# Regrouping the norm and transpose front end of a hybrid decoder block on eight cores

**Trace summary.** How to read it: one execution, slowest core, us unless ns; L and a number is a source line. 1 busy time by engine, 2 the same in 40 slices (tenths; PEclk the granted TensorE clock), 3 DMA queues, 4 the chain that set the end, 5 groups by cost and what they waited for, 6 DMA issues and landing times.

```text
span 821.2 us, 14682 instructions; the slowest of 8 cores (814.1 to 821.2 us)
## 1 busy us (share of the span) xinstructions
PE 724.4 (88%) x5000; PEld 396.3 (48%) x5000; DVE 342.7 (42%) x718; ACT 281.3 (34%) x536; POOL 202.2 (25%) x339
## 2 busy tenths in 40 slices
PE   1436777599999999999999999979999999999974
PEld 1213333254444444444444545446666666666662
DVE  2534325150634753300266666444343443444423
ACT  3423312032222222333566666422323223232232
POOL 5322144030223323311255554310100001010000
PEclk9977999699999999999999999999999999999998
DMA  9940089822368499494125321070111221112201
GB/s 223 291 92 1 0 83 155 85 27 26 27 77 136 50 130 121 37 144 40 15 27 52 28 28 14 2 125 31 53 52 53 71 86 52 53 52 78 78 28 51
DMA packets 75624, 56.86 MB, mean 69 GB/s; under 512 B 60320, under 2 KB 64416, under 8 KB 75552
## 3 DMA queue, kind: packets, MB, share of 16 engines
q0 software_dynamic: 67056, 27.60, 31.2%
q1 hardware_dynamic: 8496, 28.34, 11.0%
HBM read 75.13 MB, written 8.39 MB: 102 GB/s over the span
## 4 chain that ended last, share of the span: by engine, by line
PE 78%; DMA 12%; issue 4%; DVE 3%; ACT 2%; POOL 1%; SPq 0%; POOLq 0%; DVEq 0%; ACTq 0%
PE ps L407 45%; PE ps L716 11%; DMA sb_regB<-w_in 10%; PE ps L854 7%; PE ps L805 6%; DMA sb_regB<-x 2%; PE ps L827 1%; PE ps L817 1%; PE ps L460 1%; PE psT L432 1%; PE ps L545 1%; PE ps L554 1%; ACT sb_regB L848 1%; PE ps L795 1%; PE ps L845 1%
## 5 line engine op out<-in xcount | busy, mean ns | idle before, releaser
L407 PE MATMUL ps<-sb_regA,sb_regB 128*128 128x512 bf16 x1792 | 409.1, 386 | 35.8 <-DMA sb_regB<-w_in 23.7
L407 PEld LDWEIGHTS ps<-sb_regA,sb_regB 128*128 128x128 bf16 x1792 | 173.3, 98 | 245.1 <-issue 52.3
L716 PE MATMUL ps<-sb_wout,sb_mixT 128*128 128x512 bf16 x512 | 115.2, 379 | 0.8 <-DVE sb_regB L463 0.8
L397 POOL DMA_DIRECT2D sb_regB<-w_in x56 | 51.3, 921 | 141.9 <-PE ps L407 139.8
L484 DVE TENSOR_TENSOR sb_regB<-ps,sb_regB 128x512 bf16<-128x512 f32 x32 | 22.1, 692 | 127.2 <-PE ps L407 127.2
L716 PEld LDWEIGHTS ps<-sb_wout,sb_mixT 128*128 128x128 bf16 x512 | 48.4, 98 | 54.6 <-issue 1.1
L805 PE MATMUL ps<-sb_regB 128*128 128x128 bf16 x1024 | 62.7, 224 | 5.9 <-DVE sb_regB L798 5.9
L762 POOL TENSOR_SCALAR sb_regB<-sb_regB 128x1 f32<-128x1 f32 x32 | 6.1, 190 | 249.3 <-ACT sb_regB L787 137.5
L508 DVE SCALAR_TENSOR_TENSOR sb_regB<-sb_regB,sb_convw 128x512 bf16<-128x512 bf16 x64 | 63.8, 997 | 6.7
L854 PE MATMUL ps<-sb_regA,sb_regB 128*128 128x512 bf16 x256 | 59.5, 387 | 6.3 <-ACT sb_regB L848 6.3
L454 ACT ACTIVATE sb_regB<-psT,sb_regB 128x128 bf16<-128x128 bf16 x128 | 48.2, 457 | 47.6 <-POOL sb_regB L449 47.6
(11 more groups left out here) (85 smaller groups left out, 714.3 us busy)
## 6 DMA issues: line engine op xcount, KB each, us to landing
sb_regB<-w_in POOLq DMA_DIRECT2D x56, 256.0 KB, 7.0
sb_mixT<-x SPq DMA_DIRECT2D x16, 512.0 KB, 17.1
sb_regB<-x SPq DMA_DIRECT2D x16, 512.0 KB, 4.3
out<-sb_regB SPq DMA_DIRECT2D x16, 512.0 KB, 2.9
sb_wout<-w_kv POOLq DMA_DIRECT2D x4, 1024.0 KB, 28.2
sb_wout<-w_out POOLq DMA_DIRECT2D x4, 1024.0 KB, 14.0
sb_regB<-w_q POOLq DMA_DIRECT2D x2, 1024.0 KB, 17.1
sb_regA<-w_xo POOLq DMA_DIRECT2D x2, 1024.0 KB, 15.4
```

What stands on the lines that cost most here:

```text
L397: lambda e, slot=slot, col=col: e.dma_start(out=wblk[:, slot, :, :], in_=w_in_v[:, :, col:col + 128]),
L407: P.pe(lambda e, k=k, b=b: e.matmul(out=psf[b][:, :], lhsT=wblk[:, slot, k, :], rhs=hT[:, k, 2 + tg * 512:2 + (tg + 1) * 512], start=(k == ...
L716: P.pe(lambda e, cg=cg, jc=jc: e.matmul(out=psf[B[cg]][:, :], lhsT=mixT[:, jc, r0:r0 + 128], rhs=wout[:, jc, cg * 512:(cg + 1) * 512], sta ...
```

**Starting point.**

| | before |
|---|---|
| median of the timed runs | 820.71 us (819.72 to 821.7) |
| the profiled execution: its time, its span | 822.77 us, 821.2 us |
| TensorE busy | 724.4 us (88%) |
| VectorE, ScalarE, GpSimd busy | 342.7, 281.3, 202.2 us |
| chain that ended last: TensorE, DMA | 78%, 12% |
| idle before L407, and of it waiting for w_in | 35.8 us, 23.7 us |
| 60 to 70 us: TensorE busy, granted clock | 8.11 of 10 us, 0.66 |
| 70 to 80 us: TensorE busy, granted clock | 3.82 of 10 us, 0.90 |
| 90 to 100 us: TensorE busy, granted clock | 7.83 of 10 us, 1.00 |
| 140 to 150 us: TensorE busy, DMA share | 0, 1.14 |
| back of a tile: ScalarE copy L370, VectorE copy L374 | 1018 ns, 685 ns |
| eight transposes of a tile (L360) in the chain | 0.45 to 0.85 us |

**Task.**

```python
h = rms_norm(x, g_mix)                                   # x: 4 x 4096 x 1024, float32
gb, gc, xa, za, u, v, zb = split(h @ w_in)               # 7 projections, 1024 columns each
a  = gb * causal_dwconv3(gc * xa) * silu(za)
bo = gelu(u) * chunked_spatial_gating(gelu(v)) * silu(zb)
x  = x + concat([a, bo]) @ w_out
h = rms_norm(x, g_x); m = rms_norm(mem, g_mem)
x  = x + cross_attention(h @ w_q, m @ w_kv) @ w_xo       # 4 heads, 256 memory rows
out = rms_norm(x, g_final)
```

**Change tried.** The calls of the front end are put into another order; no operation is added, removed or resized. A new `mb_group` does the transposes and copies of a whole group of four tiles. Inside `conv0`, each token group now has first its four projections, then the transposes and copies of the next group, and then all of the norm of the group after that, where before `mid` and `back` of one tile stood around each projection and the norms between them. At the start, the loads, squares and 1/rms of tiles 4 to 7 are written ahead of the transposes of tiles 0 to 3 instead of between them, and the small constants come behind them.

```diff
-        g0 = [xfront(tt) for tt in range(4)]
+        def mb_group(g):
+            g[0][1]()
+            g[1][1]()
+            g[0][2]()
+            g[2][1]()
+            g[1][2]()
+            g[3][1]()
+            g[2][2]()
+            g[3][2]()
+
+        grp = {0: [xfront(tt) for tt in range(4)]}
+        for t_ in grp[0]:
+            t_[0]()
+        grp[1] = [xfront(tt) for tt in range(4, 8)]
         late_consts()
-        for t_ in g0:
+        mb_group(grp[0])
+        for t_ in grp[1]:
             t_[0]()
-        g1 = []
-        g0[0][1]()
-        g0[1][1]()
-        g1.append(xfront(4))
-        g0[0][2]()
-        g0[2][1]()
-        g1.append(xfront(5))
-        g0[1][2]()
-        g0[3][1]()
-        g1.append(xfront(6))
-        g0[2][2]()
-        g1.append(xfront(7))
-        g0[3][2]()
-        for t_ in g1:
-            t_[0]()
-        grp = {1: g1}
         for tg in range(4):
-            cur = grp.get(tg + 1)
-            nx2 = [] if tg + 2 < 4 else None
-            steps = [lambda tg=tg: step_gcxa(bi, bi + 1, 0, tg), lambda tg=tg: step_za(bi + 2, 0, tg),
-                     lambda tg=tg: step_gb(bi + 3, 0, tg), None]
-            for k in range(4):
-                if cur is not None:
-                    cur[k][1]()
-                if nx2 is not None:
-                    nx2.append(xfront(4 * (tg + 2) + k))
-                    if k == 2:
-                        nx2[0][0]()
-                        nx2[1][0]()
-                    if k == 3:
-                        nx2[2][0]()
-                        nx2[3][0]()
-                if steps[k] is not None:
-                    steps[k]()
-                if cur is not None:
-                    cur[k][2]()
-            if nx2 is not None:
-                grp[tg + 2] = nx2
+            step_gcxa(bi, bi + 1, 0, tg)
+            step_za(bi + 2, 0, tg)
+            step_gb(bi + 3, 0, tg)
+            if tg + 1 < 4:
+                mb_group(grp[tg + 1])
+            if tg + 2 < 4:
+                grp[tg + 2] = [xfront(tt) for tt in range(4 * (tg + 2), 4 * (tg + 2) + 4)]
+                for t_ in grp[tg + 2]:
+                    t_[0]()
```

**Effect.** The edit saved 0.64% of the run time.

The changed kernel takes 816.56 us (median); the kernel before, timed beside it, 821.7 us. The ratio is 0.9936 with a 95% interval of 0.9919 to 0.9954: about 5.3 us less.

A forecast was written before the change was run, and what follows sets the result against it. Kernel bound by TensorE, but the change acts before 105 us, where TensorE waits for the front end. Group 3 starting near 87.5 instead of 93.0 us, with the same tail, gives 5.5 us less: 815 us, range 809 to 822 us.

The forecast's parts named there:

- The transfers set the pace up to 48 us and stay as they are.: Front end up to 48 us: transfers of x and w_in set the pace and are unchanged.
- Group 1 near 59.5 us, groups 1 and 2 of 14 us each, group 3 at 87.5 us.: Front-end token groups: start near 59.5 us, some 14 us each, group 3 near 87.5 instead of 93.0 us.
- The gap of about 4 us in which TensorE only transposes: In each token group: an added gap of about 4 us with TensorE only transposing, two tiles at a time.
- VectorE's chain: Groups 1 and 2: 5.1 us scalings, 1.9 taps, some 3 smaller operations, plus waits, against 7.1 us of projections.
- a rival, lengthened to 18 us each by the lower clock: Groups 1 and 2: bursts at lower clock, 16 matmuls in 6.0 us; group 3 at 95.5, total 823 us; no separate chance.
- What is gained by the time the next weights are loaded moves all that follows by the same amount.: From about 105 to 152 us TensorE runs between weight transfers, so the front end's gain by 105 us shifts everything after equally.
- the scalings with their waits: Groups 1 and 2: 5.1 us of VectorE scalings and the waits between engines, counted within some 14 us each.

**Why the prediction was right.**

The forecast was 815 us, 5.5 us less than before; 816.56 us was measured, 5.3 us less by the ratio. The main cause of the measured gain: before, the VectorE copy that completes a token group of `hT` stood in VectorE's stream behind scalings (the norms of the group after it) that had to wait for GpSimd, so that TensorE idled 4.2 and 4.9 us ahead of groups 1 and 2; the change writes the copies ahead of those scalings. The waits fell to 1.3 us each. From the timelines of the kernel before, core 7:

```profile
56.72 2.06 POOL L514 TENSOR_TENSOR sb_mixT<-sb_mixT,sb_regB 128x512 bf16<-128x512 bf16 x1 [1.96 <-DVE sb_regB L512]
57.04 0.61 PE L360 MATMUL psT<-sb_ident,sb_regB 128*128 128x128 bf16 x8 [1.31 <-ACT sb_regA L370]
59.86 1.28 DVE L354 SCALAR_TENSOR_TENSOR sb_regB<-sb_mixT,sb_regB 128x1024 bf16<-128x1024 f32 x1 [2.08 <-POOL sb_regB L344]
61.06 0.68 DVE L374 COPY sb_regA<-psT 128x1024 bf16<-128x1024 bf16 x1
80.02 6.00 PE L407 MATMUL ps<-sb_regA,sb_regB 128*128 128x512 bf16 x16 [4.89 <-DVE sb_regA L374]
```

The transposes of the last tile (L360) had ended by 57.65 us, but its copy (L374) began at 61.06: the scaling ahead of it (L354) waited until 59.86 for 1/rms (L344), and GpSimd came to that only after its product for the convolution (L514), which held it from 56.72 to 58.78 us. Ahead of group 2 the same order of instructions, at 74.86 to 79.19 us, gave the wait of 4.89 us. Two runs show the cause from both sides. With only the four scalings moved behind the copies and the old interleaving kept, the ratio to the kernel before was 0.9904; with the change kept and only the last copy of each group put back behind the norms, TensorE waited 10 us for it in two groups and the kernel took 832.69 us, ratio 1.0179.

Point by point:

- *The transfers set the pace up to 48 us and stay as they are.* Held for the time: with the old start put back and the new loop kept, the ratio was 0.994, against 0.9936 for the whole change. It was not quite so in the traces, since group 1 started at 56.0 us there and at 58.0 us in the changed kernel (medians of the cores).
- *Group 1 near 59.5 us, groups 1 and 2 of 14 us each, group 3 at 87.5 us.* On the slowest core they started at 59.3, 73.8 and 87.6 us. The medians over the eight cores were 58.0, 72.3 and 86.4 us, and group 3 started between 85.2 and 87.8 us on them, so that the match to a tenth of a us on the core shown is luck. Against the kernel before, group 3 started 4.7 us earlier by the medians, where 5.5 was forecast. The gap of about 4 us in which TensorE only transposes was 4.6 us ahead of group 3 on core 7 (from the first transposes at 81.90 to the start at 86.53).
- *Groups 1 and 2 set by VectorE's chain; or, as a rival, lengthened to 18 us each by the lower clock.* VectorE set group 1. The VectorE timeline of the changed kernel, core 7, shows why:

```profile
59.49 1.28 DVE L354 SCALAR_TENSOR_TENSOR sb_regB<-sb_mixT,sb_regB 128x1024 bf16<-128x1024 f32 x1 [1.74 <-POOL sb_regB L344]
61.29 1.28 DVE L354 SCALAR_TENSOR_TENSOR sb_regB<-sb_mixT,sb_regB 128x1024 bf16<-128x1024 f32 x1 [0.51 <-POOL sb_regB L344]
63.09 1.29 DVE L354 SCALAR_TENSOR_TENSOR sb_regB<-sb_mixT,sb_regB 128x1024 bf16<-128x1024 f32 x1 [0.51 <-POOL sb_regB L344]
64.88 1.28 DVE L354 SCALAR_TENSOR_TENSOR sb_regB<-sb_mixT,sb_regB 128x1024 bf16<-128x1024 f32 x1 [0.51 <-POOL sb_regB L344]
66.08 0.68 DVE L484 TENSOR_TENSOR sb_regB<-ps,sb_regB 128x512 bf16<-128x512 f32 x1
```

  The scalings occupy VectorE from 59.5 to 66.1 us (four of 1.28 us, with 0.5 us between them), and L484, the product that follows the second projection, has no idle time before it: it waited for VectorE. Group 1 lasted 14.2 to 14.5 us on all cores, whether its projections took 7.1 or 8.5 us. In group 2 the rival's lower clock did appear, on every core: the projections took 8.8 to 9.9 us there, against 7.07 at the full clock, and on core 0 the granted clock was 0.66 from 70 to 80 us, so that part of the group ran at the lower level of 1.2 GHz. It cost little, for VectorE was as late as TensorE. On core 0, at the end of group 2, its taps, product and copy follow one another without idle time:

```profile
82.44 1.61 DVE L508 SCALAR_TENSOR_TENSOR sb_regB<-sb_regB,sb_convw 128x512 bf16<-128x512 bf16 x2
84.16 0.43 DVE L512 TENSOR_TENSOR sb_regB<-sb_regB 128x512 bf16<-128x512 bf16 x1
84.60 0.69 DVE L374 COPY sb_regA<-psT 128x1024 bf16<-128x1024 bf16 x1
```

  Group 2 lasted 13.8 us on the four cores whose projections took up to 9.3 us and 14.2 to 14.4 us on the four where they took 9.7 to 9.9, so the clock cost at most some 0.6 us. The lower clock never held through a whole group. The 6.0 us per 16 matmuls that the rival used were themselves a mixture (granted clock 0.59 from 80 to 86 us, before); at the lower level alone eight took 3.57 us (granted clock 0.50 from 48.4 to 52 us), 14.3 for a group's 32, which with the gap of 4 us is again near 18.
- *What is gained by the time the next weights are loaded moves all that follows by the same amount.* Held, roughly: the loads were issued 4.5 us earlier (median of the cores) and the last long weight wait ended 4.6 us earlier. A run with 6.6 us of GpSimd work put ahead of those loads, and nothing else changed, gave 821.88 us and a ratio of 1.0024: the gain was gone. Over seven kernels the issue time varied between 94 and 114 us, while the time from the issue to the end of the weight wait stayed at 44 to 47 us and the time after it at 665.5 to 668.6 us: "the same amount" holds to within some 3 us at each mark. Smaller differences there do not carry: with the old start put back the two marks lay 1.3 and 3.3 us earlier than in the changed kernel, and the time was the same.

What stays open: 2.7 us of the difference between the two profiled executions lie behind 150 us, where no instruction was changed. The rest of the kernel varies by that much between the kernels tried, so the difference is not assigned to the change. How much of the gain is the wait itself and how much TensorE's clock was not separated: with only the scalings moved, the first 16 matmuls of group 2 also ran some 1 us faster than before.

The prediction counted the scalings with their waits, but did not see that these waits were avoidable: the change writes not only the scalings but the squares and 1/rms steps behind the copies, which spreads the scalings over 6.6 us. With those steps written ahead of the projections again, the scalings took 4.9 us, group 1 lasted 11.5 instead of 14.5 us on core 0, and the kernel took 811.38 us, ratio 0.9917 (0.9900 to 0.9933); by their intervals that ratio and the change's 0.9936 are not told apart.

**What to carry to other kernels.**

When engines work through their streams in order, ask of each short instruction that releases another engine what stands ahead of it and what that is waiting for: here a copy of 0.7 us cost TensorE 4 to 10 us because of where it was written. Find next the mark through which a local gain must pass (here the issue of the next weight loads, behind which TensorE waits for transfers); here the end of the kernel followed the time at that mark to within a few us, while TensorE's busy share stayed at 88% before and after. Move only the work that blocks: shifting the four scalings did at least as much as regrouping the whole front end, by ratios of 0.9904 and 0.9936.

**What the hardware showed beyond that.**

GpSimd's power operation (L344, one column) took 0.55 us alone and 1.37 us where a VectorE scaling with two SBUF inputs ran at the same time. The GpSimd timeline of the changed kernel, core 7:

```profile
58.84 0.55 POOL L344 TENSOR_TENSOR sb_regB<-sb_regB,sb_mhalf 128x1 f32<-128x1 f32 x1 [0.50 <-POOL sb_regB L341]
59.48 0.19 POOL L341 TENSOR_SCALAR sb_regB<-sb_regB 128x1 f32<-128x1 f32 x1
59.81 1.37 POOL L344 TENSOR_TENSOR sb_regB<-sb_regB,sb_mhalf 128x1 f32<-128x1 f32 x1
61.27 0.19 POOL L341 TENSOR_SCALAR sb_regB<-sb_regB 128x1 f32<-128x1 f32 x1
```

The second L344 starts at 59.81 us, while the scaling of 59.49 us runs, and ends at 61.18 us, 0.41 us after that scaling has ended (59.49 + 1.28 = 60.77). The next scaling needs its result and starts at 61.29 us. So scaling and norm took turns at 1.80 us a tile, where four scalings that did not have to wait for their norms took 4.87 us in the run with the scalings alone moved, 1.22 each. In the same way the GpSimd product L514 took 2.06 us beside a scaling in the kernel before (from 56.72 us on core 7) and 1.15 us in the changed one. The Trainium skill, page "SBUF — State Buffer", section "Who interferes with whom", says that a VectorE instruction with two SBUF inputs contends with a GpSimd instruction that reads SBUF; and, in its rule for VectorE's two-port modes, that the one that issues first keeps the shared ports for its whole instruction while the other is blocked. This trace agrees for the scaling, which has two SBUF inputs: L344, the second to start, ended 0.41 us after it.
